# Dots in the first part of a step, sums in the rest; h in PSUM; ScalarE tables loaded by hand

### Which function is being tuned?

```python
for l in range(DEPTH):                      # DEPTH = 2
    h = rms_norm(x, attn_norm_g[l])
    x = x + hybrid_mixer(h, ...)            # 16 heads of 64, causal
    h = rms_norm(x, ffn_norm_g[l])
    x = x + peer_ffn(h, w_query[l], keys1[l], keys2[l], u[l], v[l])
return rms_norm(x, final_norm_g)

# peer_ffn, for a chunk of 128 tokens, ids = 8 heads x 16 picks per token
act = jnp.einsum('cd,chkd->chk', xi, u[ids])        # "dots"
a = jax.nn.gelu(act, approximate=False) * g
return jnp.einsum('chk,chkd->cd', a, v[ids])        # "sums"
```

### What does the change do?

The dots now end at the point of head 3, and the sums begin at head 7 and take the remaining 21 points. Gelu, gates and the transpose of the coefficients move forward to heads 4 to 7. At the end of a step ScalarE copies `h_dot` into the PSUM tile `acc`, once the previous expert sums have been added, and the dots read `acc` instead of `h_dot`. ScalarE loads the table set that holds both logarithm and exponential at the start, switches to Gelu's for the one Gelu of a step, and back.

```diff
-U_POINTS = POINTS.index("head12") + 1
-V_FIRST = POINTS.index("head14")
-U_AT = [list(range(2 * i, 2 * i + 2)) if i < U_POINTS else [] for i in range(len(POINTS))]
+U_POINTS = POINTS.index("head3") + 1
+V_FIRST = POINTS.index("head7")
+U_AT = [[g for g in range(GROUPS) if g * U_POINTS // GROUPS == i] if i < U_POINTS else [] for i in range(len(POINTS))]
...
-          + [(f"p{i}", "a") for i in range(13)] + [("coT", "a")] + [(f"p{i}", "a") for i in range(13, HEADS)]
+          + [(f"p{i}", "a") for i in range(6)] + [("coT", "a")] + [(f"p{i}", "a") for i in range(6, HEADS)]
...
+LOG_EXP = "natural_log_exp_and_others"
...
-                    if i - 1 == 13 and not FIRST(n):
+                    if i - 1 == 5 and not FIRST(n):
                         pe.wait_ge(s_coef, n)
-                    if i - 1 == 13:
+                    if i - 1 == 5:
                         transposes(n, "coT", [gel[:]]).then_inc(pb_full, 1)
...
-                    if i == 14:
+                    if i == 7:
                         take(n, PB, pb_full, "coT")
...
-                    if i == 13 and not FIRST(n):
+                    if i == 4 and not FIRST(n):
                         weigh(n - 1)
...
             def weigh(m):
 
                 act.wait_ge(s_dot, (m + 1) * PICKS + PICKS)
+                nc.scalar.preload_act_table(ACT.Gelu)
                 nc.scalar.activation(gel[:], dots[:], ACT.Gelu).then_inc(s_gel, 1)
-
+                nc.scalar.preload_act_table_set(LOG_EXP)
+
+            nc.scalar.preload_act_table_set(LOG_EXP)
...
                 rsqrt(n + 1, 1, stat[:, 4:5], stat[:, 8:9])
+                act.wait_ge(s_acc_free, n + 1)
+                act.wait_ge(s_h, 4 * n + 4)
+                nc.scalar.copy(acc[:], h_dot[:]).then_inc(s_hot, 1)
...
-                    if i == 13 and not FIRST(n):
+                    if i == 4 and not FIRST(n):
                         weights(n - 1)
...
                 if i == 0:
-                    dve.wait_ge(s_h, 4 * m + 4)
+                    dve.wait_ge(s_hot, m + 1)
...
-                    nc.vector.tensor_tensor_reduce(row, row, h_dot[:], 1.0, 0.0, ALU.mult, ALU.add,
+                    nc.vector.tensor_tensor_reduce(row, row, acc[:], 1.0, 0.0, ALU.mult, ALU.add,
                                                    dots[:, i * G + j:i * G + j + 1]).then_inc(s_dot, 1)
```

More of the change, by code:

```diff
@@ L320, in trunk @@
         s_idsf = sem("s_idsf")
+        s_hot = sem("s_hot")
         s_idT = sem("s_idT")
```

### Where does the old version spend its time?

How to read it: one execution, slowest core, us unless ns; L and a number is a source line. 1 busy time by engine, 2 the same in 40 slices (tenths; PEclk the granted TensorE clock), 3 DMA queues, 4 the chain that set the end, 5 groups by cost and what they waited for, 6 DMA issues and landing times.

```text
span 3488.9 us, 30773 instructions
## 1 busy us (share of the span) xinstructions
PE 1939.2 (56%) x10529; PEld 1127.1 (32%) x10529; DVE 2005.6 (57%) x4889; ACT 561.4 (16%) x1065; POOL 2333.5 (67%) x2096
## 2 busy tenths in 40 slices
PE   7535357663866647653486436765376664750054
PEld 5433224332434323342153322443233432420011
DVE  1297823787157870668427792378716686088800
ACT  2410220013201141001310023001310113110000
POOL 1037866778667776668757786677766787678775
PEclk9667578865888558875697657875588855885588
DMA  5259999999999989999999999999999998999998
GB/s 211 81 201 414 323 379 412 412 377 324 389 412 413 350 303 411 411 413 351 370 413 411 413 328 385 412 412 368 325 392 412 414 355 315 412 410 336 387 408 341
DMA packets 318074, 1273.86 MB, mean 365 GB/s; under 512 B 35808, under 2 KB 37600, under 8 KB 301536
## 3 DMA queue, kind: packets, MB, share of 16 engines
q0 software_dynamic: 294912, 1073.87, 80.1%
q1 hardware_dynamic: 23008, 198.03, 13.9%
HBM read 1269.66 MB, written 2.10 MB: 365 GB/s over the span
## 4 chain that ended last, share of the span: by engine, by line
POOL 42%; DMA 23%; issue 13%; PE 12%; DVE 5%; ACT 4%; POOLq 0%; ACTq 0%; DVEq 0%
POOL ring L417 28%; POOL ring L436 13%; DMA ring<-in_v_dram,stage_v 11%; DMA ring<-in_u_dram,stage_u 10%; PE acc L676 4%; PE pa L482 3%; PE pa L471 3%; DMA w_ring<-in_w_blocks_dram 2%; DVE ring L1222 2%; PE pb L458 1%; ACT L800 1%; ACT L794 1%; PE yp L633 0%; PE yp L581 0%; ACT L793 0%
## 5 line engine op out<-in xcount | busy, mean ns | idle before, releaser
L417 POOL DMA_INDIRECT ring<-in_u_dram,stage_u x1024 | 1315.6, 1285 | 411.9 <-issue 297.0
L1222 DVE CUSTOM_DVE_ANT_0 ring<-ring,h_dot 128x1024 f32<-128x1024 f32 x1024 | 1219.0, 1224 | 258.1 <-DMA ring<-in_u_dram,stage_u 230.0
L436 POOL DMA_INDIRECT ring<-in_v_dram,stage_v x1024 | 994.5, 971 | 523.0 <-issue 287.8
L676 PE MATMUL acc<-ring,spread 128*32 128x512 f32 x4096 | 640.8, 762 | 390.0 <-DMA ring<-in_v_dram,stage_v 389.5
L471 PE MATMUL pa<-hT,w_ring 128*128 128x128 f32 x3584 | 440.8, 286 | 86.7 <-DVE scr L984 72.3
L471 PEld LDWEIGHTS pa<-hT,w_ring 128*128 128x128 f32 x3584 | 430.3, 202 | 123.9 <-issue 103.7
L676 PEld LDWEIGHTS acc<-ring,spread 128*32 128x32 f32 x4096 | 142.4, 127 | 797.3 <-issue 791.8
L482 PE MATMUL pa<-w_ring,hT 128*128 128x384 f32 (+1 forms) x768 | 283.2, 533 | 88.5 <-DMA w_ring<-in_w_blocks_dram 87.8
L458 PE MATMUL pb<-consts,scr 128*128 128x128 f32 (+1 forms) x408 | 116.8, 417 | 358.0 <-ACT scr L800 308.0
L1140 DVE MAX8 top<-scr 128x8 f32<-128x128 f32 x256 | 52.7, 279 | 414.7 <-ACTq L860 414.1
L482 PEld LDWEIGHTS pa<-w_ring,hT 128*128 128x128 f32 x768 | 165.7, 220 | 205.6 <-DMA w_ring<-in_w_blocks_dram 95.6
(11 more groups left out here) (155 smaller groups left out, 1974.1 us busy)
## 6 DMA issues: line engine op xcount, KB each, us to landing
w_ring<-in_w_blocks_dram SPq DMA_DIRECT2D x104, 1536.0 KB, 9.2
w_ring<-in_w_blocks_dram SPq DMA_DIRECT2D x24, 1024.0 KB, 8.0
ring<-in_u_dram,stage_u POOLq DMA_INDIRECT x1024, 7.3
ring<-in_v_dram,stage_v POOLq DMA_INDIRECT x1024, 11.2
x_all<-in_x_dram SPq DMA_DIRECT2D x4, 512.0 KB, 12.7
out_dram<-x_all SPq DMA_DIRECT2D x4, 512.0 KB, 6.0
w_kf<-in_w_in_kf_dram SPq DMA_DIRECT2D x8, 152.0 KB, 11.9
ffn_gain<-in_ffn_g_dram SPq DMA_DIRECT2D x2, 512.0 KB, 11.9
```

The lines of the kernel that those rows point to most:

```text
L417: pool.indirect_dma_start(out=ring[:, u_slot(i, j), :], out_offset=None, in_=u_d, in_offset=bass.IndirectOffsetOnAxis(ap=stage_u[:, i * G ...
L436: pool.indirect_dma_start(out=ring[:, v_slot(i, j), :], out_offset=None, in_=v_d, in_offset=bass.IndirectOffsetOnAxis(ap=stage_v[:, i * G ...
L676: mm = nc.tensor.matmul(acc[j * QUAD:(j + 1) * QUAD, c * 512:c * 512 + 512], spread[:, q % 2, j, first:first + QUAD], ring[:, v_slot(i, j) ...
L1222: nc.vector.tensor_tensor_reduce(row, row, h_dot[:], 1.0, 0.0, ALU.mult, ALU.add, dots[:, i * G + j:i * G + j + 1]).then_inc(s_dot, 1)
```

### What were the times without the change?

| | |
|---|---|
| Time, median of 3 runs | 3501.17 us (3483.02 to 3514.87) |
| The profiled execution's own time | 3491.0 us |
| Its span | 3488.9 us |
| TensorE (matmul) busy | 1939.2 us, 56% |
| VectorE (DVE) busy | 2005.6 us, 57% |
| ScalarE (ACT) busy | 561.4 us, 16% |
| GpSimd (POOL) busy | 2333.5 us, 67% |
| Moved by DMA | 1273.86 MB, mean 365 GB/s |
| Chain of work that ended last | GpSimd 42%, DMA 23%, issue 13%, TensorE 12%, DVE 5%, ACT 4% |

### Faster or slower?

The edit saved 6.0% of the run time.

The kernel after took 3289.68 us (median of 4 runs, 3284.25 to 3293.68), the kernel before 3501.15 us (median of 4 runs). The ratio is 0.9398, 95% interval 0.9352 to 0.9444: 6.0% faster, by 211 us.

The account below looks back on a forecast made before the run. It took transfers to set the steady step's time, slowed beside the dots by GpSimd's issue. Steps gave 7 x 11 = 77 us, the tail's dots 19, together 96 us: 3405 us, range 3335 to 3480.

Parts of the forecast that it names:

- GpSimd's issues of the u rows: Beside the dots: issue takes 1997 instead of about 940 ns while DVE reads both operands from SBUF; PSUM should free it.
- the term for the steps: Steady steps: each takes some 397 instead of 408 us, counted as 7 x 11 = 77 us.
- The forecast step: One steady step, weighting to weighting: some 397 us instead of 408, with 386 us of transfers at 413 GB/s.
- the squeezed dots' part: Dots' part of a step: DVE needs about 200 us for dots, mixer and four heads, where transfers take 189.
- 3 us a head: Stick-breaking heads: hand-loaded tables drop most of 48 loads of 1283 ns, shortening each head by some 3 us.
- The tail: After the last step's mixer: 128 dots at 1.3 instead of 1.45 us each give 19 us.
- The rival: Dots crowd out the mixer's chain, both parts become latency-bound: step 415 us, time about 3540 us; slower had chance 0.09.

### Why was the prediction right in direction and wrong in size?

I forecast 3405 us, 96 us less, in a range of 3335 to 3480. The time fell by 211 us to 3289.68, more than twice as far and below the range. The main cause of the fall is the one that I named, GpSimd's issues of the u rows freed by reading h from PSUM: about half of the 211 us. What failed is the sum: the term for the steps was too small, and the time up to the first weighting and the turn from dots to sums had no term.

In this part a dot is DVE's product of one gathered row with h, a sum is TensorE's accumulation of one gathered row, and the weighting, once per tile, lies at the turn from dots to sums; a full step is the time from one weighting to the next. "New places" are the dots ended at head 3 and the sums begun at head 7; "hand-loaded tables" are ScalarE's table loads put in by hand.

**The main cause was named rightly.** The prediction said that GpSimd's issue of a u row is held up while DVE reads both operands of a dot from SBUF, and that reading h from PSUM frees it. With h in PSUM alone the kernel before fell from 3492.24 us (its median in that comparison) to 3388.07 us, and the kernel after with h put back in SBUF took 3387.74 us, 98 us more than with it; each against its own kernel before, that is 3.0% of the time both ways (ratios 0.9704, and 0.9698 against 0.9398). This is the largest single part, about half of the gain. The mean issue of a u row went from 1285 to 943 ns from before to after, the DMA beside the dots from 327 to 411 GB/s, and the dot stayed at 1.22 us: DVE gained nothing, its neighbour did. The Trainium skill has this rule in "SBUF — State Buffer", section "Who interferes with whom": a DVE instruction with two SBUF inputs contends with a GpSimd instruction that reads SBUF. The trace agrees: GpSimd's copies of the ids (SBUF to SBUF) fell as well, from a mean of 429 ns before to 245 after, and with only h put back in SBUF they took 338. The same section infers that a DVE `tensor_tensor` does not hold up GpSimd's making of descriptors; here, with a product and sum over two SBUF tensors on DVE and indirect DMAs issued by GpSimd, issues beside a dot took up to 1997 ns against about 940, and the measurement decides for this pair.

**The forecast step was 397 us; it takes 391.7.** Two errors. First, the interval I read as a step, 407.7 us, was the mean of seven, one of which holds the tail and took 373.3; the six full ones took 413.4. Against the floor of 386 us (159 MB at 413 GB/s) a step had 27 us to win, not 22. Second, I let the squeezed dots' part eat half of it, with 200 us for 189 us of transfers. In a step of the kernel after, its 128 dots run from 2172.3 to 2357.2, 185 us, and in the 39 us up to its weighting 409 GB/s move with DVE busy 36.7 us. The term was 7 x 11 = 77 us; six steps alone gave 6 x 21.7 = 130.5 us.

**The turn from dots to sums was not in the sum.** With h in PSUM alone a full step still takes 401.8 us, since GpSimd stands still for 12 to 19 us at each turn: the ring is full and the first sum waits on Gelu, the coefficients and the stick-breaking heads around them, with a table load at nearly every function. With h in PSUM, hand-loaded tables take 5 us off (396.8), the new places, where the turn lies among heads of one exponential each, take 5 off (396.4), and both take 10 (391.7). The prediction priced the table loads at 3 us a head and then gave them no term. The turn does not hold all ten: from the last dot to the first sum, either part cuts 17.4 us to about 11, and both together no further. In the new places the tables save their time at the output projection and the first queries instead, where the time lost by moving less than 413 GB/s fell from 6.4 to 2.1 us a step.

**The start was not in the sum at all.** In the first step no rows are fetched, so nothing hides ScalarE: the first ids came at 205.2 us before and at 183.3 after, 22 us from the tables (184.1 with tables alone). The first weighting came 47.6 us earlier. Not all of the other 26 us is gain, since the new places also put the weighting earlier in a step: alone, they brought the first weighting 16.0 us forward and made the last interval 15.4 us longer; on top of the other two parts, 5.1 and 3.3 us. I had looked only at steady steps and the tail.

**The tail** was near its term. Its 128 dots took 154 us from the first to the start of the last instead of 178, 24 us less for 19 forecast. But the last interval and what follows it gave only 20.1 us (14.9 and 5.2), where the forecast had 30, the 19 and a seventh 11: with the new places more of the last step lies behind its weighting.

In all, the forecast had 66 us for six steps, 30 for the last interval and the tail, and nothing for the start. The traced executions show 130.5, 20.1 and 47.6, together 198.2 us; the other 13 of the 211 us lie between the traced executions and the medians.

**The rival**, 3540 us from dots that crowd out the mixer's chain, did not come. With the new places alone the time was 3458.19 us, faster by 0.8%, even with the slow issue.

**The parts do not simply add.** Three ratios of 0.9704 (h), 0.9856 (tables) and 0.9917 (places) have the product 0.9485, and together gave 0.9398. It is the tables that give more in company: 1.4% of the time alone, and 2.0 to 2.2% on top of h, of the places or of both. The gap is hardly wider than the intervals (0.4 points either way for each ratio). In the traced executions they took 1.9 us off a full step alone and 4.7 to 5.9 beside the other parts. One reading is that GpSimd's pace beside dots from SBUF hid the shorter ScalarE chain; against it stands that with the new places the tables took 5.9 us off even so (407.8 to 401.9). The windows say instead that the tables save where a stretch waits on ScalarE: in the old places at the turn, where the DMA fell short by 4.1 us a step before and by 14.3 with h in PSUM, and in the new ones at the output projection, by 5.9 and 6.4. No run set out to show this.

What is left in a full step over the floor is 5.7 us. In the one step looked at closely the stretches under 400 GB/s were the turn, 380, and the output projection with the first queries, 375. I made no run on these.

### What carries over to other kernels?

Where GpSimd issues the DMAs that feed a bound kernel, look at the length of its issues beside each DVE operation: here a dot with one operand in PSUM cost DVE the same and left GpSimd nearly alone. Split the span into start, full steps and tail before dividing by the number of steps, and give each its own term; an off-path chain such as ScalarE's table loads is paid in full where no transfers cover it, and again wherever a ring runs full. When a first limit goes, look where its time reappears: h in PSUM took 22 us a step off the dots' stretch, and 10 of them came back at the turn. And read such a gain from more than one trace, as the 1.9 us a step that the tables gave in one pair of kernels were 4.7 to 5.9 in the other three pairs.

### What did the runs show that I had not expected?

GpSimd's issue locks to DVE's rhythm. With dots back to back every 1.14 us it issued one row for two dots, 2.29 us apart; where the dots started 1.28 us apart, it issued one row for each dot, 1.28 us apart, with the DMA at 410 GB/s (the end of the tail before, whose issues took about 0.97 us). The timeline of the kernel before there:

```profile
3264.19 1.22 DVE L1222 CUSTOM_DVE_ANT_0 ring<-ring,h_dot 128x1024 f32<-128x1024 f32 x1
3265.25 0.97 POOL L417 DMA_INDIRECT ring<-in_u_dram,stage_u  x1 [0.30 <-issue]
...
3265.47 1.23 DVE L1222 CUSTOM_DVE_ANT_0 ring<-ring,h_dot 128x1024 f32<-128x1024 f32 x1
3266.53 0.98 POOL L417 DMA_INDIRECT ring<-in_u_dram,stage_u  x1 [0.30 <-issue]
```

So one instruction pair ran in two modes, and the median issue (986 ns) hid what the mean (1285 ns) and the maximum (1997 ns) showed. What picks the mode was not tried.

Automatic loads were placed at nearly every change between logarithm and exponential: 184 loads of 1283 ns, where one set that holds both left 17. In "ScalarE: Activation LUTs", section "Table sets: the hidden batching unit", the Trainium skill has logarithm and exponential share one such set at one load; the trace agrees, since between the Gelus no load is left. The 214 us that the 167 dropped loads took on ScalarE were worth 48 us of time alone and 65 us with h in PSUM.
